# A hybrid conv/pool decoder layer with a mixture of experts: first loads split, pool branch and router reordered, the end's fetches issued behind the last weights

## The edit

- **First loads.** Each load of `ada` is cut in two halves with a semaphore each, and the part of `w_in` for branch b is cut in its gate half and its other half.
- **Pool branch.** VectorE takes the pool branch's two differences around the layer norm's variance instead of behind the whole layer norm; `diff` has a buffer of its own; TensorE multiplies the pool branch before it transposes its last rows, and begins the first chunk of the output projection with branch a. GpSimd's copy of the pool rows follows its windows.
- **Second norm.** VectorE adds the squares of chunks 0 to 6, and TensorE sums over partitions with two matmuls (as the profile counts them, twice that) instead of eight, between the halves of the last modulation row, which ScalarE now copies before it modulates h.
- **Router.** `w_rt` is the stationary operand and h moves past it, chunk by chunk as h gets ready, 64 rows by 288 tokens; the sigmoid is taken there and three transposes turn the scores back. The first products of the shared expert follow at once, ahead of the last modulation vector and of the transposes of h for the gather.
- **End.** The fetches of the last gate vector, of x and of the final gain are issued behind the last step's weights; the last-but-one step's scatters stand one by one between the chunks of the last product; VectorE adds x to each chunk of `acc` as it is complete.

```diff
-                sp.dma_start(ada[slot][:, :, :],
-                             w_ada[0, :, group * D:(group + 1) * D].rearrange("(c p) n -> p c n", p=P)
-                             ).then_inc(ada_in[slot], 16)
+                w = w_ada[0, :, group * D:(group + 1) * D].rearrange("(c p) n -> p c n", p=P)
+                for h in range(2):
+                    ks = slice(h * C // 2, (h + 1) * C // 2)
+                    sp.dma_start(ada[slot][:, ks, :], w[:, ks, :]).then_inc(ada_in[slot][h], 16)
...
-                a, b = ((3 * DA, 3 * DA + 2 * DB), (0, 3 * DA), (3 * DA + 2 * DB, 3 * DA + 2 * DB + DC))[i]
+                a, b = ((3 * DA + DB, 3 * DA + 2 * DB), (3 * DA, 3 * DA + DB), (0, 3 * DA),
+                        (3 * DA + 2 * DB, 3 * DA + 2 * DB + DC))[i]
...
             sp.dma_start(x_keep, xT[:, :, :]).then_inc(x_kept, 16)
-            sp.wait_ge(psum_full, J.full("row5"))
+            sp.wait_ge(act_read, J.read("row5"))
+            for q in range(4):
+                sp.dma_start(gf_keep[:, q * (D // 4):(q + 1) * (D // 4)], mod_row[32 * q:32 * q + N_SEQ_ALL, :]
+                             ).then_inc(gf_kept, 16)
...
             load_gu(LOADS[4])
+            load_d(LOADS[4])
             for a in range(NT):
                 sp.wait_ge(act_read, J.read(f"ht{2 * a + 1}"))
                 sp.dma_start(h_rows[a * TT:(a + 1) * TT, :], h_tok[:, a, :]).then_inc(h_rows_out, 16)
-            load_d(LOADS[4])
...
-                if step is STEPS_L[L]:
-                    sp.wait_ge(y_full, early_last + 1)
-                    sp.dma_start(gf_sb[0:N_SEQ_ALL, :], gf_keep).then_inc(gf_in, 16)
-                    sp.dma_start(gf_sb[N_SEQ_ALL:N_SEQ_ALL + 1, :], b_ada[:, 5 * D:6 * D]).then_inc(gf_in, 16)
-                    sp.dma_start(xE[:, :, :], x_keep).then_inc(x_back, 16)
-                    sp.dma_start(g_bc[:, :], final_norm_g.rearrange("(o d) -> o d", o=1).broadcast_to([TT, D])
-                                 ).then_inc(g_bc_in, 16)
...
+            sp.wait_ge(y_full, early_last + 1)
+            sp.dma_start(gf_sb[0:N_SEQ_ALL, :], gf_keep).then_inc(gf_in, 16)
+            sp.dma_start(gf_sb[N_SEQ_ALL:N_SEQ_ALL + 1, :], b_ada[:, 5 * D:6 * D]).then_inc(gf_in, 16)
+            sp.dma_start(xE[:, :, :], x_keep).then_inc(x_back, 16)
+            sp.dma_start(g_bc[:, :], final_norm_g.rearrange("(o d) -> o d", o=1).broadcast_to([TT, D])).then_inc(g_bc_in, 16)
...
-            mean_square(ready("ln_var"), DB, dve_read)
-            dve.wait_ge(ln_rt, 1)
-            chain(nc.vector.reciprocal(rstd[:, :], rstd[:, :]))
-            nc.vector.tensor_tensor(vb[:, :, :], vb[:, :, :], by_token(rstd[:, :], CB), ALU.mult).then_inc(lnn, 1)
             dve.wait_ge(act_read, J.read(f"ba{CA - 1}"))
             nc.vector.tensor_tensor(cat[:, 0:CA, :], va[:, :, :], ba[:, :, :], ALU.mult).then_inc(cat_a, 1)
...
-            take_mod(4)
+
+            difference(0)
+            mean_square(ready("ln_var"), DB, dve_read)
+            difference(1)
+            dve.wait_ge(ln_rt, 1)
+            chain(nc.vector.reciprocal(rstd[:, :], rstd[:, :]))
+            nc.vector.tensor_tensor(vb[:, :, :], vb[:, :, :], by_token(rstd[:, :], CB), ALU.mult).then_inc(lnn, 1)
...
+                if 0 < c < C - 1:
+                    dve.wait_ge(sq_ready[1], c + 1)
+                    chain(nc.vector.tensor_tensor(sq2[:, 0, :], sq2[:, 0, :], sq2[:, c, :], ALU.add))
+                if c == C - 2:
+                    nc.vector.tensor_copy(sq2[:, 1, :], sq2[:, 0, :]).then_inc(sq_summed, 1)
...
-            dve.wait_ge(acc_added, ADDS)
-            dve.wait_ge(x_back, 16)
-            for c in range(C):
+                dve.wait_ge(acc_added, LAST + c + 1)
                 nc.vector.scalar_tensor_tensor(xE[:, c, 0:SEQ], acc[:, c, 0:SEQ], mod[:, 5, c, 0:1], xE[:, c, 0:SEQ],
                                                ALU.mult, ALU.add).then_inc(xe_ready, 1)
...
+            out_part(0, branch_a, first=True)
+            pe.wait_ge(steps_ready, 3)
             new_rows_of("p", pc, CC, CA + CB, WP, SP)
             mod_of(4)
...
+            rows_of(0, 5, between=mean_square_2)
             pe.wait_ge(router_in, 32)
             ps = start("router")
+            for k in range(C):
+                pe.wait_ge(h_prompt[1], k + 1)
+                nc.tensor.matmul(ps[0:E, 0:SEQ], w_rt[:, k, :], hT[:, k, 0:SEQ], start=(k == 0), stop=(k == C - 1))
+            pe.wait_ge(h_sample[1], 1)
+            for k in range(C):
+                ins = nc.tensor.matmul(ps[0:E, SEQ:T], w_rt[:, k, :], hT[:, k, SEQ:T], start=(k == 0), stop=(k == C - 1))
+            done(ins)
...
+            shared_up("sg0", 0, 0, range(C // 2))
+            pe.wait_ge(act_read, J.read("router"))
+            ps = start("score")
             for a in range(NT):
-                for k in range(C):
-                    ins = nc.tensor.matmul(ps[0:TT, a * E:(a + 1) * E], hT[:, k, a * TT:(a + 1) * TT], w_rt[:, k, :],
-                                           start=(k == 0), stop=(k == C - 1))
+                ins = nc.tensor.transpose(ps[0:TT, a * E:(a + 1) * E], scoreT[:, a * TT:(a + 1) * TT], ident[0:E, 0:E])
             done(ins)
...
+            pe.wait_ge(y_lo_done, L)
+            pe.wait_ge(scat_done, L)
             for k in range(C):
-                if k == 2:
-                    pe.wait_ge(y_lo_done, L)
-                    pe.wait_ge(scat_done, L)
-                    for c in range(C):
-                        scatter(LAST + c, (L - 1,), c)
+                scatter(LAST + k, (L - 1,), k)
```

More of the change, by code:

```diff
@@ L191, in plan_jobs @@
     s("ln_var", "dve")
-    for k in ("new_a_prompt", "new_a_sample", "new_b_prompt", "new_b_sample", "new_p_prompt", "new_p_sample"):
+    for k in ("new_a_prompt", "new_a_sample", "new_b_prompt", "new_b_sample"):
+        b(k, "act")
+    for m in range(CC):
+        b(f"pool{m}", "dve")
+    for k in ("new_p_prompt", "new_p_sample"):
         b(k, "act")
     s("mod4", "dve")
-    for m in range(CC):
-        b(f"pool{m}", "dve")
     for c in range(C):
@@ L201, in plan_jobs @@
     s("router", "act")
+    s("score", "dve")
+    j.add("sg0", 2, "act")
+    j.add("su0", 3, "dve")
     s("mod5", "dve")
     for k in range(2 * NT):
-        b(f"ht{k}", "act")
-    j.add("sg0", 2, "act")
-    j.add("su0", 3, "dve")
+        j.add(f"ht{k}", 4 + k % 4, "act")
     j.add("rank", 4, "dve")
@@ L306, in layer @@
         va = at(73.5, "va", [P, CA, T])
-        diff = at(77.125, "diff", [P, CC, T])
+        diff = at(200, "diff", [P, CC, T])
         sig = at(79.5, "sig", [P, T])
@@ L316, in layer @@
         rstd = at(197.5, "rstd", [P, T])
-        smallv = at(198.75, "smallv", [P, 3, C])
+        smallv = at(198.8125, "smallv", [P, 3, C])
         place = at(199, "place", [P, P])
@@ L320, in layer @@
         gates = at(204.125, "gates", [TT, NT, E])
-        dum = at(198.875, "dum", [1, 2])
+        dum = at(198.9375, "dum", [1, 2])
         rankm = at(201, "rankm", [TT, NT, E])
@@ L329, in layer @@
         vecs = at(203.75, "vecs", [P, 3, 38])
-        badaT = at(204.25, "badaT", [P, 6, C])
+        badaT = at(198.625, "badaT", [P, 6, C])
         pw = at(204.5, "pw", [P, CC, P])
@@ L353, in layer @@
         score = at(191, "score", [TT, NT, E])
+        scoreT = at(191.75, "scoreT", [E, T])
         sel = at(201, "sel", [TT, NT, E])
@@ L398, in layer @@
         bada_in, pw_in, router_in = sem("bada_in"), sem("pw_in"), sem("router_in")
-        ada_in = [sem("ada_in0"), sem("ada_in1")]
-        win_in = [sem("win_in_b"), sem("win_in_a"), sem("win_in_c")]
+        ada_in = [[sem(f"ada_in{i}_half{h}") for h in range(2)] for i in range(2)]
+        win_in = [sem("win_in_b_gate"), sem("win_in_b"), sem("win_in_a"), sem("win_in_c")]
         wout_in = sem("wout_in")
@@ L414, in layer @@
         ua_done, win_done = sem("ua_done"), sem("win_done")
+        sq_summed = sem("sq_summed")
         sq_ready = [sem("sq_ready1"), sem("sq_ready2"), sem("sq_ready3")]
@@ L506, in load_in @@
             def load_in(i):
-                a, b = ((3 * DA, 3 * DA + 2 * DB), (0, 3 * DA), (3 * DA + 2 * DB, 3 * DA + 2 * DB + DC))[i]
+                a, b = ((3 * DA + DB, 3 * DA + 2 * DB), (3 * DA, 3 * DA + DB), (0, 3 * DA),
+                        (3 * DA + 2 * DB, 3 * DA + 2 * DB + DC))[i]
                 sp.dma_start(w_in_sb[:, :, a:b], w_in_v[:, :, a:b]).then_inc(win_in[i], 16)
             load_in(0)
+            load_in(1)
             sp.wait_ge(psum_full, J.full("row1"))
             load_ada(1, 2)
-            load_in(1)
             load_in(2)
+            load_in(3)
             sp.wait_ge(psum_full, J.full("row0"))
@@ L618, in _ @@
                 pool.dma_start(vec_rows[(6 + i) * C:(7 + i) * C, :], v.rearrange("(c p) -> c p", p=P)).then_inc(bada_in, 16)
+            pool.wait_ge(psum_full, J.full("row2"))
             pool.wait_ge(pw_z, 1)
@@ L635, in _, with take_steps @@
             pool.wait_ge(pads, 7)
[L637 to L640, removed]
```

(129 more changed lines are left out.)

3 lines of the change are left out of this document (1 added, 2 removed).

## The program it belongs to

```python
mod = silu(c) @ w_ada + b_ada                       # six groups of 1024: sh_m, sc_m, g_m, sh_f, sc_f, g_f
h = rms_norm(x, norm_mix_g) * (1 + sc_m) + sh_m
xa, ca, ba, a_b, g_b, p_c = split(h @ w_in)         # 3*384, 2*384, 256 columns
ya = ba * causal_conv(ca * xa, taps=3)
yb = silu(layer_norm(causal_conv(a_b * sigmoid(g_b), taps=31) + bias))
yc = ((windowed_mean(p_c, windows=(2, 4, 8, 16)) - p_c) @ pool_w) * pool_scale
x = x + g_m * (concat(ya, yb, yc) @ w_out)
h = rms_norm(x, norm_ffn_g) * (1 + sc_f) + sh_f
scores = sigmoid(h @ w_router)                      # 64 experts, top 8 within the best 4 of 8 groups
gates = 2.5 * chosen scores / their sum
routed = sum_e gates[:, e] * ((silu(h @ w_gate[e]) * (h @ w_up[e])) @ w_down[e])    # hidden width 256
shared = (silu(h @ ws_gate) * (h @ ws_up)) @ ws_down
x = x + g_f * (routed + shared)
y = rms_norm(x, final_norm_g)
```

## Baseline

| what | before |
|---|---|
| measured, median of 3 runs (range) | 748.89 us (747.68 to 750.21) |
| the profiled execution: its own time, its span | 746.27 us, 744.5 us |
| TensorE busy, VectorE, ScalarE, GpSimd | 639.0, 294.2, 147.7, 73.1 us |
| moved by DMA, mean rate | 260.89 MB, 350 GB/s |
| first pool windows ready | 122.64 us |
| layer norm's variance read by VectorE | 124.76 us |
| second norm's matmuls (16) | 173.18 to 177.22 us |
| selection of experts begins on VectorE | 193.49 us |
| first expert step's gate and up product ends | 232.90 us |

### One profiled run, no edit

How to read it: one execution, slowest core, us unless ns; L and a number is a source line. 1 busy time by engine, 2 the same in 40 slices (tenths; PEclk the granted TensorE clock), 3 DMA queues, 4 the chain that set the end, 5 groups by cost and what they waited for, 6 DMA issues and landing times.

```text
span 744.5 us, 11092 instructions
## 1 busy us (share of the span) xinstructions
PE 639.0 (86%) x3962; PEld 357.1 (48%) x3962; DVE 294.2 (40%) x876; ACT 147.7 (20%) x253; POOL 73.1 (10%) x109
## 2 busy tenths in 40 slices
PE   3589998697999999997989999999797689299392
PEld 3357775475974444553534554454333244046141
DVE  2429946234441244353433344344323033123145
ACT  3131113103512212121111122121202011012023
POOL 4000311901010010000100001001000001000000
PEclk9899999699799999999999999999989799699697
DMA  8999653943976999999999999999999999965932
GB/s 274 407 410 398 245 226 124 393 187 146 377 289 234 421 420 419 418 421 409 414 418 420 420 405 416 420 412 422 418 420 418 420 420 421 419 287 212 421 134 64
DMA packets 48107, 260.89 MB, mean 350 GB/s; under 512 B 6629, under 2 KB 10369, under 8 KB 23203
## 3 DMA queue, kind: packets, MB, share of 16 engines
q1 hardware_dynamic: 41750, 248.74, 82.5%
q0 software_dynamic: 5616, 10.42, 3.8%
q10 hardware_dynamic: 685, 1.01, 0.6%
HBM read 262.68 MB, written 4.16 MB: 358 GB/s over the span
## 4 chain that ended last, share of the span: by engine, by line
PE 59%; DMA 26%; SPq 7%; ACT 3%; DVE 2%; issue 2%; POOL 1%; DVEq 0%; ACTq 0%
PE gu_ps L1765 21%; DMA gu_w<-in_w_up 21%; PE y_ps L1797 8%; DMA w_in_sb<-in_w_in 5%; PE y_ps L1570 3%; PE gu_ps L1570 3%; PE bank L1698 3%; PE bank L1570 3%; SPq L530 2%; PE bank L1699 2%; PE gu_ps L1687 2%; PE bank L1512 2%; PE gu_ps L1512 2%; SPq L531 2%; PE y_ps L1512 2%
## 5 line engine op out<-in xcount | busy, mean ns | idle before, releaser
L1765 PE MATMUL gu_ps<-gu_w,xg 128*32 128x512 f32 (+2 forms) x1248 | 215.2, 629 | 41.0 <-DMA gu_w<-in_w_up 40.5
L1765 PEld LDWEIGHTS gu_ps<-gu_w,xg 128*32 128x32 f32 (+2 forms) x1248 | 71.1, 128 | 182.4 <-issue 182.4
L1797 PE MATMUL y_ps<-d_w,hidT 128*32 128x512 f32 (+2 forms) x624 | 105.8, 596 | 0.5 <-ACT hidT L829 0.5
L1202 DVE TENSOR_TENSOR hidg<-silg,gu_ps 128x256 f32<-128x256 f32 x30 | 18.5, 617 | 196.4 <-ACT silg L827 195.3
L1698 PE MATMUL bank<-scat,y_lo 128*128 128x288 f32 x232 | 75.1, 342 | 2.4 <-DVE acc L1363 2.3
L696 POOL DMA_INDIRECT x_rows<-h_rows,slot_i x30 | 32.1, 1070 | 443.6 <-DVE slot_v L1269 439.6
L1363 DVE TENSOR_TENSOR acc<-bank,acc 128x288 f32<-128x288 f32 x120 | 54.5, 457 | 46.6 <-PE bank L1699 42.8
L1699 PE MATMUL bank<-scat,y_hi 128*128 128x288 f32 x232 | 65.5, 297 | 0.0
L1284 DVE SCALAR_TENSOR_TENSOR y_lo<-y_ps,slot_v,y_hi 128x1024 fp32r<-128x1024 f32 x29 | 37.2, 1284 | 52.7 <-ACT y_hi L837 52.7
L837 ACT ACTIVATE y_hi<-y_ps,slot_v 128x1024 fp32r<-128x1024 f32 x29 | 32.3, 1114 | 123.8 <-PE y_ps L1797 123.8
L1797 PEld LDWEIGHTS y_ps<-d_w,hidT 128*32 128x32 f32 (+2 forms) x624 | 31.5, 122 | 50.1 <-issue 49.1
(11 more groups left out here) (368 smaller groups left out, 611.0 us busy)
## 6 DMA issues: line engine op xcount, KB each, us to landing
gu_w<-in_w_gate SPq DMA_DIRECT2D x64, 1024.0 KB, 15.5
gu_w<-in_w_up SPq DMA_DIRECT2D x64, 1024.0 KB, 20.1
d_w<-in_w_down SPq DMA_DIRECT2D x64, 1024.0 KB, 21.8
ada<-in_w_ada SPq DMA_DIRECT2D x6, 4096.0 KB, 20.7
w_in_sb<-in_w_in SPq DMA_DIRECT2D x1, 4608.0 KB, 30.4
w_out_sb<-in_w_out SPq DMA_DIRECT2D x1, 4096.0 KB, 17.7
w_in_sb<-in_w_in SPq DMA_DIRECT2D x1, 3072.0 KB, 37.7
x_keep<-xT SPq DMA_DIRECT2D x1, 1152.0 KB, 6.1
```

What stands on the lines that cost most here:

```text
L1765: ins = nc.tensor.matmul(gu_ps[rows_of_part[t], 0, :], tokens_of(step, t, k), gu_w[part.slot][:, :, k, :], start=(k == 0), stop=(k == C - 1))
L1797: ins = nc.tensor.matmul(y_ps[rows_of_part[t], cols], hidT[:, f, rows_of_part[t]], d_w[part.slot][:, f, cols], start=(f == 0), stop=(f == ...
```

## Forecast, written ahead of the run

Bounds: a TensorE chain up to 232 us, then the weight queue, with the last step waiting for its weights. Front 18 us (4, 8, 1, 5) plus end 12 us sum to 30 us: 719 us predicted, range 709 to 732.

## On the chip

Change in run time: -2.2%.

The kernel after takes 732.05 us (median of 4 runs, 731.51 to 733.86), against 748.8 us for the kernel before (4 runs): a ratio of 0.978 (95% interval 0.976 to 0.980), 16.8 us faster. The forecast was 719 us, with a range of 709 to 732. The direction was right, the size was forecast at almost twice what came, and the time lies just above the range.

A forecast was written before the change was run, and what follows sets the result against it.

The forecast's parts named there:

- the end: Last step: last weights issued first, so it starts at about 693 instead of 705.29 us; 12 us, capped by TensorE.
- The front: Everything before the first expert step: first loads, pool branch, second norm and router, together 18 us sooner.
- the front's gain comes through the middle whole: Expert steps paced by the weight queue: an earlier first step frees weight slots earlier, so the front's saving comes through whole.
- The first loads: Start of the chain, 37.71 us wait for 3 MB of w_in: half now suffices, 4 us.
- The pool branch: Second pool window, begun at 130.98: can start near 123.6, with branch a projected while the reciprocal queues; 8 us.
- The second norm: Second norm on TensorE: drops fourteen matmuls but half a row group goes ahead of it; 1 us.
- The router: Router, 7.68 us after all of h: as eight chunks following h ends about 6 us sooner, less added transposes; 5 us.
- my first theory of the result: Follow-up theory on the end's scatters: one block stays within 2 us of one-by-one with x awaited last, 724 to 728 us.
- The way to slower that was named: Tail: late x fetch and scatters ahead of last products hold it up while TensorE's clock drops; 752 us, slower 0.02.

## Afterwards

### Why the prediction was right in direction and wrong in size

The kernel became 16.8 us faster, 748.8 to 732.05 us, and was forecast 30 us faster. **The main cause of the measured gain is the rearranged pool branch:** with that branch alone put back on all engines the kernel took 742.54 us, 10.5 us more than the changed kernel. **The main cause of the missing part is the end:** forecast at 12 us, it gave nothing that could be resolved; with the end alone put back the kernel took 733.12 us, against 732.05 us. The end did win its time at one place and lost it at two others. The front, forecast at 18 us, gave 14.7 us by the traces, its terms being off in both directions. Of these terms only the pool branch, and one loss behind the router, were tried by a run of their own; the first loads, the second norm and the router's own gain are read from the traces of the two kernels.

- **That the front's gain comes through the middle whole: right.** The first expert step starts 14.7 us earlier (225.78 to 211.12) and a late step, at 646.50 before, 14.3 us earlier. Between them, from 246 to 600 us of the trace before, the DMA share is 1.01 or 1.02 in each of the stretches read, and a slot is refilled as soon as a product frees it, so what sets the start sets the end. The pool branch put back alone says the same: 10.7 us at the end of the output projection in the traces, 10.5 us in the measured time.

- **The first loads, forecast 4 us: 1.5 us.** The step that failed took the chain's line for a wait, "6.03, 37.71 us, DMA w_in", as if TensorE could start earlier by all that the load is shortened. The timeline before has a second condition right behind the first:

```profile
42.99 0.42 DVE L969 TENSOR_TENSOR h1T<-h1T,mod 128x256 f32<-128x256 f32 x1
43.80 0.30 PEld L1570 LDWEIGHTS y_ps<-h1T,w_in_sb 128*128 128x128 f32 x2 [1.84 <-DVE h1T L969]
43.83 0.48 PE L1570 MATMUL y_ps<-h1T,w_in_sb 128*128 128x288 f32 x1 [1.67 <-DMA w_in_sb<-in_w_in]
```

  h was ready at 43.41 us, so the weights were the last to come by only about 0.4 us. The 1.5 us that were won are those, and 1.1 us by which h itself came sooner; 0.6 us of these are there when the transposes of x begin (12.18 and 11.58 us), and where the rest comes from is not shown.

- **The pool branch, forecast 8 us: about 10.7 us.** The mechanism was as forecast: the second pool window, which had begun at 130.98 us for want of a difference that stood behind the layer norm on VectorE, begins at 121.64, and branch a is projected in the gap. The output projection ended 12.2 us sooner, 1.5 of it from the first loads. The term was too small because it left out the clock: before, TensorE stood for 9.1 us and then ran the first output chunk at the low level for a part (6.30 us, where a chunk takes 3.88 at full clock, so 2.4 us of the 2.7 that the forecast lacked); after, the longest wait there is 2.5 us and the granted clock over 108 to 140 us is 1.00. The wait before:

```profile
136.81 2.26 PE L1512 MATMUL gu_ps<-diff,pw 128*128 128x288 f32 x4 [9.06 <-DVE diff L1107]
```

  and after:

```profile
127.44 0.75 PE L1540 MATMUL bank<-diff,pw 128*128 128x288 f32 x2 [2.45 <-DVE diff L1120]
```

  With the branch put back the clock is 0.83 over that stretch. The two levels are 1.2 and 2.4 GHz, 0.50 and 1.00 in the profile's numbers. The Trainium skill (TensorE: Matmul & The Clock Gate, "HAM oscillation — how this bites in real kernels") describes a loop in which each wait for data sends the engine back to the lower clock; the wait of 9.1 us here agrees. Behind the shorter one of 2.5 us in the changed kernel the clock stayed at 1.00.

- **The second norm, forecast 1 us: 0.9 us.** The sums over partitions are twelve matmuls fewer as the profile counts them, 4 for 16, and not fourteen as the forecast had it, but half a modulation row now goes ahead of them.

- **The router, forecast 5 us: 1.5 us.** Up to the selection it was right: that began 17.6 us earlier, 4.5 us more than the norm before it. A part of this is the clock, which the forecast had not counted: the router's 48 matmuls before followed a wait of 4.14 us and ran at 0.54 and then 0.50, 7.68 us in all; those after followed one of 2.52 us and ran at 1.00. Then 2.9 us of the gain went again. The PSUM plan gave the ranks a bank from which ScalarE was still copying a transposed part of h; TensorE stood 2.09 us, and behind that the clock was 0.51 and 0.63 over eight us, so that eight matmuls of the shared expert took 3.89 us instead of 2.2. With the ranks alone moved to a bank that was free the kernel took 728.99 us, 3.1 us less, and the clock stayed at 1.00. The step that failed is that the forecast ended with the router's own matmuls and transposes, as if nothing behind them changed, and did not look at which bank the next tile would take.

- **The end, forecast 12 us: nothing.** The first half of the reasoning was right. SyncE's queue had stood at a wait while the DMA engines had a busy share of 0.26 over 17 us, and now the last weights are asked for in time, from 642.70 us on instead of 678.92. The Trainium skill (DMA: Bandwidth & Descriptors, "Anatomy of one DMA — SWDGE (gpsimd) path") notes that a semaphore wait is held by the issuing sequencer, before dispatch, and not by the DMA engines; the trace before agrees, with 30.4 us of waiting at that one place in SyncE's order and no later weight asked for meanwhile. Of TensorE's wait, 9.04 us before the last product, nothing is left. With only the fetches' new order kept, and both other edits of the end taken back, the kernel took 723.45 us: 9.7 us less than with the whole end put back. The forecast 12 us for this was about 3 us too high: it let the last step begin 2.8 us behind the end of the down product of the step before (690.24, so 693), where in the trace after it begins 5.7 us behind it (677.19 and 682.92).
  The step that failed is the sentence that the fetches land behind the weights "about in time". x was issued at 665.67 us and landed at 692.2, where the last step had begun at 682.92. The change also put VectorE's wait for x in front of the first of its eight additions. These free the two PSUM banks that the scatters use, and the scatters now stood between the chunks of the product. So a fetch that is needed only for the residual stopped the product: TensorE stood for 4.46 us, and the next two chunks and a part of the third ran at clock 0.50, 1.94 us each instead of 1.06. The two chunks ahead of that wait also took 1.94 us each, but so they do (1.93 and 1.94 us) with VectorE's wait for x moved behind the additions and with the fetches issued earlier, so they are not the price of that wait. With the wait for x moved behind the additions the kernel took 728.04 us, 4.0 us less; with the fetches issued ahead of the down weights 726.04 us, 6.0 us less.
  The second loss was not foreseen by my first theory of the result either, which expected the one-by-one scatters to cost less than 2 us. With the wait for x already moved, putting the scatters back in one block saved another 4.6 us. By the two timelines the product itself costs 1.6 us of this (14.3 against 12.7 us, from its first scatter or matmul to its end); the clock is down at its start in both, and comes back behind the third scatter with the scatters one by one (688.30 us), and with the block during the second chunk, before the first scatter (687.02 us). Another 2.3 us lie between the product and the transposes of the gated hidden rows, since VectorE's multiply-adds come only when the product is over (a wait of 2.24 us), and 1.4 us in slower transposes, again at the lower clock. Against this the product begins 0.7 us sooner (683.04 against 683.75 us). This split is read from one trace of each kernel; only the 4.6 us in sum is shown by the runs. Nor is it the price of that order in every kernel: with the fetches ahead of the down weights, where x lands in time and VectorE adds it chunk by chunk, the scatters also stand one by one and the kernel took 726.04 us, only 2.6 us more than with the block.

- **The way to slower that was named** (late x and scatters ahead of the last products holding up the tail) was the mechanism that took the end's gain. It was priced only as a reason for a slower kernel, with 0.02, and not as what it was, a deduction from the likeliest case. The range of 709 to 732 us, built around the full 12 us of the end, was missed by 0.05 us.

### What to carry to other kernels

Ask of each wait in the chain what comes second: a load that ends last by 0.4 us is worth 0.4 us, however long its line. When a fetch is moved behind others, look for the first instruction that waits for it in each engine's order, and what that engine holds meanwhile; here a residual that TensorE needed only some 18 us later (706.46 against 688.25 us, where it came to stand) held two PSUM banks, and three orders (fetch, wait, scatters) had to fit together for the 9.7 us that one of them was worth. Where a gap on TensorE is closed or opened, price the clock behind it too: here moving one tile to get rid of a wait of 2.1 us gave 3.1 us, and rearranging the work around one of 9.1 us gave over 10. But don't take the fall of the clock for granted from the length of the wait.

### What the runs showed of the hardware that was not expected

- The length of a wait alone does not tell whether the granted clock falls. A wait of 1.25 us in the midst of short matmuls left it at 1.00, one of 2.09 us at nearly the same place was followed by 0.51 over the next 4 us. But the same wait of 2.52 us ahead of the router's matmuls left it at 1.00 in the changed kernel, and was followed by 0.71 over 5.9 us in the kernel with the pool branch put back. What decides between the two is not shown.
- The same 1.1 MB fetch of x took 5.5 us from issue to landing ahead of the last weights, 18.2 us behind their gate and up part and 26.5 us behind all of them. Its place in the order, not its size, set its time.
